# First feed-forward block by one Strassen step for the gate and up products of hidden chunks 1 to 21

### Which function is being tuned?

```python
D_MODEL, D_FF = 1024, 2816

def rms_norm(x, g):
    return x * lax.rsqrt(jnp.mean(x * x, axis=-1, keepdims=True) + 1e-6) * g

def swiglu(x, w_gate, w_up, w_down):
    return (jax.nn.silu(x @ w_gate) * (x @ w_up)) @ w_down

def encoder_layer(x, ...):
    h = x + 0.5 * rms_norm(swiglu(rms_norm(x, ff1_pre_g), ff1_w_gate, ff1_w_up, ff1_w_down), ff1_post_g)
    mix, rows = token_mixer(rms_norm(h, mix_pre_g), ...)
    h = h + rms_norm(mix, mix_post_g)
    h = h + 0.5 * rms_norm(swiglu(rms_norm(h, ff2_pre_g), ...), ff2_post_g)
    return rms_norm(h, final_g), rows
```

### Which lines change?

A chunk's gate and up weights (each 1024x128, cut into two halves of 512 rows) form a 2x2 block matrix A: A11 and A12 are the two halves of gate, A21 and A22 those of up. The input, 1024 rows by two tiles of 512 slots, is a 2x2 block matrix B. From chunk 1 on, A times B is computed by seven block products and not eight (the Winograd form): sums S1 to S4 of weight blocks, made by GpSimd for each chunk, and T1 to T4 of input blocks, made by VectorE once. All seven weight operands are split into high and low for each chunk, in one buffer each; the seven input blocks of these products stay split in SBUF. The products gather in four PSUM banks; ScalarE copies intermediate states of two of them out between products, and VectorE adds the copies to other banks.

A chunk is then 84 gate and up matmuls and 48 of a down slice that belongs to an earlier pair of chunks, set between the products (`STEADY`). Chunk 0 is by ordinary products while the input arrives, and the squares of the input are summed by 16 fp32 matmuls between these (4 before, after sums on VectorE and GpSimd). The input's buffer is given up; `xT` is read again, 4 MB, after the last block product. Constants, masks and the first past keys and values are loaded after the block and not at the start. In the diff, the helper names `product_n`, `high_n`, `low_n`, `add_n`, `copy_n`, `down_n` and `quarter_n` are counts of finished steps on a semaphore.

```diff
+BANK_X, BANK_Y, BANK_Z, BANK_V = 4, 5, 6, 7
+FIRST_BANK = {"g0": BANK_Z, "g1": BANK_X, "u0": BANK_Y, "u1": BANK_V}
...
+PRODUCT = {"A12": (BANK_Z, "B21"), "A11": (BANK_X, "B11"), "S1": (BANK_Y, "T1"), "S2": (BANK_X, "T2"), "S4": (BANK_Y, "B22"),
+           "S3": (BANK_X, "T3"), "A22": (BANK_V, "T4")}
+OPS = list(PRODUCT)
+
+STEADY = ["A12", "A11", "A22", 0, "S1", "S2", 1, "S4", "S3", 2, 3]
+HIGH_ORDER = ["A11", "A12", "A22", "S1", "S2", "S4", "S3"]
+LOW_ORDER = ["A11", "A22", "S1", "A12", "S2", "S4", "S3"]
+ADD_ORDER = ["S1", "S2", "S4", "S3"]
+COPY_ORDER = ["g0", "u1", "g1", "u0"]
...
+            def load_a11_a21(c):
+                if c > 1:
+                    sp.wait_ge(op_added, add_n(c - 1, "S3"))
+                    sp.wait_ge(op_ready, low_n(c - 1, "A11"))
+                elif c:
+                    sp.wait_ge(op_ready, 2)
+                sp.dma_start(flat(a_raw[:, 0, :, :]), half_of(wg1, c, 0)).then_inc(a11_in, 16)
+                sp.dma_start(flat(a_raw[:, 1, :, :]), half_of(wu1, c, 0)).then_inc(a21_in, 16)
...
+            def load_a22(c):
+                if c > 1:
+                    sp.wait_ge(product_done, product_n(c - 1, "A22"))
+                elif c:
+                    sp.wait_ge(op_hi_ready, FIRST_SPLITS.index("A22") + 1)
+                sp.dma_start(flat(op_sum[:, op_slot("A22"), :, :] if c else first_fp32("A22")), half_of(wu1, c, 1)).then_inc(a22_in, 16)
...
-            load_ff1(0)
+            load_a11_a21(0)
             sp.dma_start(gains[:], gains_d).then_inc(gains_in, 16)
+            for k in range(KH):
+                load_x(k)
+            load_a12(0)
+            load_a22(0)
+            for k in range(KH, KC):
+                load_x(k)
+            load_a11_a21(1)
+            sp.dma_start(lamv[:], lam_d).then_inc(lam_in, 16)
+            load_a12(1)
+            load_a22(1)
+            for c in range(1, HIDDEN):
+                n = c + 1
+                if n == HIDDEN:
+                    load_last_down(0)
+                    load_last_down(1)
+                    break
+                load_a11_a21(n)
+                if c == 1:
+                    load_down(n, 0)
+                    load_down(n, 1)
+                load_a12(n)
+                load_a22(n)
+                if c > 1:
+                    load_down(n, 0)
+                    load_down(n, 1)
+
+            sp.wait_ge(product_done, PRODUCTS)
             for k in range(KC):
-                sp.dma_start(resid[:, k, :], xT[k, :, :]).then_inc(x_in[k], 16)
-            load_ff1(1)
+                sp.dma_start(resid[:, k, tile(0)], xT[k, :, tile(0)]).then_inc(x_again[0], 16)
+            for j in range(2):
+                load_mix(("V", 0, j))
+            for k in range(KC):
+                sp.dma_start(resid[:, k, tile(1)], xT[k, :, tile(1)]).then_inc(x_again[1], 16)
+            sp.wait_ge(d1_full, Y_DONE + NT * KC)
+            load_mix(("K", 0))
+            load_mix(("Q", 0))
             sp.dma_start(cst[:], consts_d).then_inc(const_in, 16)
             sp.dma_start(keep[:], sb_keep_d).then_inc(const_in, 16)
-            sp.dma_start(lamv[:], lam_d).then_inc(lam_in, 16)
-            for n in range(2, RING):
-                load_ff1(n)
-            sp.dma_start(masks[:].rearrange("p a b c -> p (a b c)"), sb_masks_d).then_inc(masks_in, 16)
             sp.dma_start(kadd[:], past_k[0, :, :]).then_inc(kadd_in, 16)
             sp.dma_start(flat(vadd), past_v[0, :, :]).then_inc(vadd_in, 16)
-            for n in range(RING, len(FF1)):
...
+            def product(c, op):
+
+                pe.wait_ge(op_ready, low_n(c, op))
+                bank, block = PRODUCT[op]
+                if op == "S2":
+                    pe.wait_ge(copied, copy_n(c, "g0"))
+                elif op == "S3":
+                    pe.wait_ge(copied, copy_n(c, "g1"))
+                elif op == "S4":
+                    pe.wait_ge(copied, copy_n(c, "u1"))
+                elif c == 1:
+                    if op in ("A12", "A11"):
+                        pe.wait_ge(gate_done, 1 + int(op == "A11"))
+                    else:
+                        pe.wait_ge(h_done, 1 + int(op == "A22"))
+                elif op == "A11":
+                    pe.wait_ge(copied, copy_n(c - 1, "u0"))
+                else:
+                    pe.wait_ge(combined, 3 * (c - 2) + ("A12", "S1", "A22").index(op) + 1)
+                for k in range(KH):
+                    if c == 1:
+                        pe.wait_ge(op_lo_x, X_SPLIT_N[block, k])
+                    hi, lo = x_operand(block, k)
+                    last = split3(pe, ps[:, bank, :], op_hi[:, op_slot(op), k, :], op_lo[:, op_slot(op), k, :], hi, lo,
+                                  start=k == 0 and op in ("A11", "S1", "A12", "A22"), stop=k == KH - 1)
+                last.then_inc(product_done, 1)
...
+            def first_chunk():
+                pe.wait_ge(ones_ready, 1)
+                for k in range(KH):
+                    pe.wait_ge(op_lo_x, X_SPLIT_N["B12", k])
+                    for n, (part, op) in enumerate((("g", "A11"), ("u", "A21"))):
+                        if k == 0:
+                            pe.wait_ge(op_ready, n + 1)
+                        last = first_slice(part, op, 0, k)
+                    if k == KH - 1:
+                        last.then_inc(product_done, 1)
+                    input_sums([k])
+                input_sums(range(KH, KC))
+                pe.wait_ge(lam_prod, 1)
+                pe.matmul(bank_pairs[1][:, 0, 0:2], ones[0:HD, :], lamp[:], start=True, stop=True).then_inc(lam_sum, 1)
+                for n, (part, op) in enumerate((("g", "A12"), ("u", "A22"))):
+                    pe.wait_ge(op_ready, 2 + n + 1)
+                    for k in range(KH):
+                        if n == 0:
+                            pe.wait_ge(op_lo_x, X_SPLIT_N["B22", k])
+                        last = first_slice(part, op, 1, k)
+                    last.then_inc(product_done, 1)
+
+            def down_slice(c, i):
+
+                n, d = down_n(c, i), 4 * (c % 2) + i
+                if i == 0 and c % 2 == 0:
+                    pe.wait_ge(hl_done, NT * c)
+                if i % 2 == 0:
+                    pe.wait_ge(wd_ready, quarter_n(c, i // 2))
+                if n > 2:
...
-            for i in range(FF_ITERS):
-                ffn(i)
+            first_chunk()
+            for c in range(1, HIDDEN):
+                for item in program(c):
+                    if item in OPS:
+                        product(c, item)
+                    else:
+                        down_slice(c, item)
             last_out()
...
+            def op_high(c, op):
+
+                if op[0] == "S":
+                    act.wait_ge(op_added, add_n(c, op))
+                else:
+                    act.wait_ge({"A11": a11_in, "A12": a12_in, "A22": a22_in}[op], 16 * (c + 1))
+                if c > 1:
+                    act.wait_ge(product_done, product_n(c - 1, op))
+                elif op in ("S2", "S4"):
+                    act.wait_ge(product_done, 1)
+                act.activation(op_hi[:, op_slot(op), :, :], op_fp32(op), ACT.Copy).then_inc(op_hi_ready, 1)
+
+            def copy_out(c, part):
+
+                op = {"g0": "A11", "u1": "S1", "g1": "S2", "u0": "S3"}[part]
+                act.wait_ge(product_done, product_n(c, op))
...
+            def op_low(c, op):
+
+                dve.wait_ge(op_hi_ready, high_n(c, op))
+                if op in ("S1", "A22"):
+                    dve.wait_ge(op_added, add_n(c, "S2" if op == "S1" else "S1"))
+                elif op in ("S2", "A12"):
+                    dve.wait_ge(op_added, add_n(c, "S4"))
+                dve.tensor_tensor(op_lo[:, op_slot(op), :, :], op_fp32(op), op_hi[:, op_slot(op), :, :].bitcast(F32),
+                                  ALU.subtract).then_inc(op_ready, 1)
...
+            def gate_sum(c, t):
+
+                op, bank = (("A12", BANK_Z), ("S4", BANK_Y))[t]
+                g = h_part(c, f"g{t}")
+                dve.wait_ge(product_done, product_n(c, op))
+                dve.wait_ge(copied, copy_n(c, f"g{t}"))
+                dve.tensor_tensor(g, ps[:, bank, :], g, ALU.add).then_inc(combined, 1)
+                dve.wait_ge(combined, 3 * (c - 1) + t + 1)
+                dve.tensor_tensor(g, g, rstd[:, tile(t)], ALU.mult).then_inc(gate_done, 1)
+
+            def up_sums(c):
+
+                u0, u1 = h_part(c, "u0"), h_part(c, "u1")
+                dve.wait_ge(product_done, product_n(c, "A22"))
+                dve.wait_ge(copied, copy_n(c, "u0"))
+                dve.tensor_tensor(u1, u0, u1, ALU.add)
+                dve.tensor_tensor(u0, ps[:, BANK_V, :], u0, ALU.add).then_inc(combined, 1)
...
+            def add_down(c, i):
+
+                n, d = down_n(c, i), 4 * (c % 2) + i
+                bank = bank_pairs[d % 2]
+                dve.wait_ge(d1_full, n)
+                if n > KC:
+                    dve.wait_ge(y_done, n - KC)
```

(216 more changed lines are left out.)

511 lines of the change are left out of this document (297 added, 214 removed).

### What does the profiler show before the change?

How to read it: one execution, slowest core, us unless ns; L and a number is a source line. 1 busy time by engine, 2 the same in 40 slices (tenths; PEclk the granted TensorE clock), 3 DMA queues, 4 the chain that set the end, 5 groups by cost and what they waited for, 6 DMA issues and landing times.

```text
span 1253.9 us, 15260 instructions; the slowest of 8 cores (1241.8 to 1253.9 us)
## 1 busy us (share of the span) xinstructions
PE 1202.4 (96%) x6432; PEld 1035.3 (83%) x6432; DVE 650.8 (52%) x850; ACT 407.7 (33%) x633; POOL 222.2 (18%) x162
## 2 busy tenths in 40 slices
PE   6999999999999999999999978889999999879996
PEld 5788888888888888888888856778999888879996
DVE  6443534343434343434343387766655444578875
ACT  6312121212111111111121245545443422567762
POOL 2101010101000000000000147522423220312201
PEclk9999999999999999999999989999999989989998
DMA  8111111111021212121111110321313013388870
GB/s 257 39 46 51 51 51 51 51 39 55 24 68 34 67 34 67 34 66 36 51 51 51 51 34 1 116 57 41 99 40 100 6 38 103 108 251 273 261 257 18
DMA packets 29524, 98.06 MB, mean 78 GB/s; under 512 B 3600, under 2 KB 6032, under 8 KB 29328
## 3 DMA queue, kind: packets, MB, share of 16 engines
q1 hardware_dynamic: 29456, 97.08, 24.8%
HBM read 94.94 MB, written 2.13 MB: 77 GB/s over the span
## 4 chain that ended last, share of the span: by engine, by line
PE 86%; DVE 6%; issue 3%; ACT 2%; DMA 2%; POOL 1%; SPq 0%; DVEq 0%; ACTq 0%; POOLq 0%
PE ps L616 37%; PE ps L771 11%; PE ps L606 7%; PE ps L608 7%; PE ps L607 7%; PE ps L898 6%; PE ps L899 6%; PE ps L799 2%; PE ps L876 1%; PE ps L742 1%; DVE x L1461 1%; DMA raw<-w_v 1%; DMA resid<-xT 1%; DVE resid L1455 1%; DVE sq L1445 1%
## 5 line engine op out<-in xcount | busy, mean ns | idle before, releaser
L616 PE MATMUL ps<-x,wh 128*128 128x512 f32 x1376 | 368.3, 389 | 0.0
L616 PEld LDWEIGHTS ps<-x,wh 128*128 128x128 f32 x1376 | 258.2, 188 | 54.5 <-issue 0.5
L616 PE MATMUL ps<-x,wl 128*128 128x512 f32 x688 | 211.8, 389 | 0.0
L1054 ACT ACTIVATE wh<-raw 128x1024 fp32r<-128x1024 f32 x90 | 94.3, 1050 | 230.3 <-DMA raw<-wg 218.1
L1933 POOL TENSOR_TENSOR tmp<-tmp,rstd 128x512 f32<-128x512 f32 x44 | 56.5, 1306 | 621.8 <-ACT tmp L1106 621.8
L616 PEld LDWEIGHTS ps<-x,wl 128*128 128x128 f32 x688 | 129.1, 188 | 26.9
L1425 DVE TENSOR_TENSOR wl<-raw,wh 128x1024 fp32r<-128x1024 f32 x66 | 101.1, 1532 | 81.2 <-ACT wh L1054 81.2
L606 PE MATMUL ps<-hh,wh 128*128 128x512 f32 x352 | 137.3, 390 | 0.0
L608 PE MATMUL ps<-hh,wl 128*128 128x512 f32 x352 | 136.9, 389 | 0.0
L607 PE MATMUL ps<-hl,wh 128*128 128x512 f32 x352 | 136.9, 389 | 0.0
L1498 DVE TENSOR_TENSOR y<-ps,y 128x1024 f32<-128x1024 f32 x72 | 88.2, 1224 | 81.2 <-PE ps L608 78.8
(11 more groups left out here) (218 smaller groups left out, 1876.1 us busy)
## 6 DMA issues: line engine op xcount, KB each, us to landing
raw<-wg SPq DMA_DIRECT2D x44, 512.0 KB, 4.8
raw<-wu SPq DMA_DIRECT2D x44, 512.0 KB, 5.3
raw<-wd SPq DMA_DIRECT2D x44, 512.0 KB, 4.7
resid<-xT SPq DMA_DIRECT2D x8, 512.0 KB, 10.3
raw<-w_v SPq DMA_DIRECT2D x8, 512.0 KB, 4.7
raw<-w_k SPq DMA_DIRECT2D x8, 512.0 KB, 3.5
raw<-w_q SPq DMA_DIRECT2D x8, 512.0 KB, 4.2
raw<-w_o SPq DMA_DIRECT2D x8, 512.0 KB, 9.6
```

The costliest lines, as they stand in the source:

```text
L616: last = pe.matmul(bank[:, t, :], wa[:, slot, k, :], ra[:, k, tile(t)], start=(k == 0 and wa is wh and ra is xh), stop=(k == KC - 1 and wa ...
L1054: act.activation(wh[:, SLOT[piece], :, :], raw[:, SLOT[piece], :, :], ACT.Copy).then_inc(w_hi, 1)
```

### How long did it take before?

| what | value |
|---|---|
| time, median of 3 runs (lowest, highest) | 1355.85 us (1254.99, 1364.44) |
| the profiled execution: its own time, its span | 1255.89 us, 1253.9 us |
| spans of the 8 cores in it | 1241.8 to 1253.9 us |
| TensorE matmul busy | 1202.4 us (96%), 6432 matmuls |
| VectorE, ScalarE, GpSimd busy | 650.8 us (52%), 407.7 us (33%), 222.2 us (18%) |
| chain that ended last: TensorE, VectorE | 86%, 6% |
| chain, line 616 (gate and up of the first block); 606 to 608 (its down) | 37%; 7% each |
| DMA | 98.06 MB, 78 GB/s over the span |

### What happened to the run time?

The kernel now needs 1.4% less time.

The changed kernel takes 1236.78 us (median of 4 runs, 1235.53 to 1249.3). Its ratio to the kernel before is 0.9862, 95% interval 0.9843 to 0.988: it is faster by 1.4%, about 17 us. The profiled execution took 1235.77 us, its span 1234.0 us on core 4.

A forecast was written before the change was run, and what follows sets the result against it. TensorE alone was taken to set the pace in the first feed-forward block; -57 + 8 + 4 = -45 us from the lowest run, 1254.99 us, gave 1210 us, range 1190 to 1240.

The forecast's parts named there:

- -57 in the loop: First feed-forward block: 21 chunks each lose 12 of 96 gate and up matmuls, 252 x 0.227 = 57 us off the path.
- +8 at the start: Block's start: more fp32 matmuls, chunk 0 finished before chunk 1 gets its banks, input sums occupying VectorE; 8 us lost.
- +4 at the end: At the end: last chunk's hidden state, re-read input and later loads may cost some 4 us.
- 0.82 for faster by over 2%: Whole kernel: chance 0.82 of over 2% faster, 0.12 of within 2%, 0.06 of over 2% slower.
- without a gap: Loop: added VectorE 18 us, ScalarE 11 us and GpSimd 8 us all fit under a chunk's 29.9 us of matmuls.
- The strongest way to be slower: Loop: in-order VectorE misses a return per chunk; 3.5 us in each of 21 costs 74 us, near 1284 us; over 2% slower 0.06.
- is free as soon as its product ends and is wanted again a chunk later: Single-buffered operands: load, sum, high and low have over 20 us; tightest returns some 5 us; no gap expected in the loop.
- Sixteen fp32 matmuls in place of four: Block's start: 16 fp32 matmuls replace 4 that took 3.63 us; about 11 us more, part hidden while the input arrives.

### Why was the prediction right in direction and wrong in size?

The forecast was -45 us, by -57 in the loop, +8 at the start and +4 at the end; measured were about -17. The time lies in the forecast range, but the saving is less than half of the forecast, and 0.82 for faster by over 2% was misplaced. The main cause is the start of the block, which cost 35 us and not 8.

*The loop, right.* Taking 12 of 96 gate and up matmuls out of each of 21 chunks was forecast to be worth 0.227 us for each matmul, without a gap, though VectorE's work grows by half. The trace shows 884 matmuls in 200 us before and after. With 240 matmuls put back into the loop its end came 54.2 us later (240 x 0.227 = 54.5), and the one run took 55.2 us more. The strongest way to be slower, VectorE missing a return in each chunk, did not happen.

*The end, not told from its spread.* From the last down product to the end the cores took on average 3.2 us longer (538.8 against 535.6 us), forecast 4. But kernels with the same code behind the block took from 535.4 us (with the 240 matmuls put back) to 538.8 us there, so the agreement can be luck.

*The start, wrong: 35 us and not 8.* The loop saves 57.2 us, but on average over the cores the last down product starts only 22.0 us earlier (691.9 against 713.9 us), so 35.2 us went, 30.0 of them before chunk 2. Chunk 0 took 11.4, chunk 1 with the wait behind it 18.6. The step that failed is the sentence that each single-buffered operand "is free as soon as its product ends and is wanted again a chunk later", with over 20 us between, so that chunk 1 got nothing but a share of the 8 us. It holds from chunk 2 on. Chunk 1 has another order, with the product of A22 last, and the other engines prepare chunk 2 only after its results; so the operands made from A22 had to be loaded, summed and split while TensorE stood: 9.70 us of waiting and 2.6 us of matmuls at half clock behind it. Inside chunk 1, TensorE also waited 3.87 us for VectorE, which was still splitting sums of the input, with half clock behind that too.

Two edits show what chunk 1's order costs. With A22 moved to fifth place in it the loop ended 7.1 us earlier and the kernel took 1228.51 us; some 5 us of this was won inside chunk 1, whose long wait that product now fills, and 2.1 us of it in the wait before chunk 2. With the preparation in the order of the later chunks as well, the loop ended another 5.6 us earlier, and the wait before chunk 2 was 2.4 us on average. So 12.7 us of the 35.2 are a matter of order alone: some 5 us inside chunk 1, some 7.7 us in the hand-over to chunk 2.

*The squares, priced right but not hidden.* Sixteen fp32 matmuls in place of four were put at 11 us more, part of it hidden. On TensorE's timeline they did cost 10.9 us, and chunk 0 ended 11.4 us later. But summed in fp32r they freed only 3.4 us at the loop's end alone (4.0 with the hand-over mended). TensorE then waited for ScalarE's squares, so that the second half of chunk 0 began only 4.8 us earlier on average, and this half ran in part at half clock and ended 2.6 us earlier.

*What is left.* The three edits together bring the loop's end 16.7 us earlier, 691.9 to 675.2 us. Of the other 18.5 us, 8.5 are in chunk 0 (it ends at 47.4 us on average, 38.9 us in the kernel before), 5.4 in chunk 1 with the wait behind it, and some 4.6 behind. The traces name the later first matmul (2.0 us on average) and VectorE's list, busy for 33.3 of the 34 us from 33 to 67 us in the changed kernel; this part was read from the traces and not tried by an experiment, and its cause stays open. Whether all that was won in the block arrives at the end is open too. By the loop's end alone the ratio to the kernel before would be 0.976 with chunk 1's order mended and 0.973 with the squares in fp32r as well; measured were 0.9739 (0.9665 to 0.9814) and 0.9764 (0.9711 to 0.9818), and both intervals hold the expected number.

### What carries over to other kernels?

A change that speeds up a loop can lose in the first rounds what it wins in the others. Here the first round had another order than the loop, hence another distance between the end of a use and the next need, and single buffers turned that into a chain of load, sum and split on the path. So check the first round's returns one by one, not only the steady ones. When an engine's work at the start is cut, look at what stands right behind it. And when an edit gains what was expected, look in the trace where it gained: moving one product won more in the wait that it filled than in the wait for which it was moved.

### What was not expected of the hardware?

In the changed kernel a wait of 3.9 us or 9.7 us on TensorE was followed by about 13 matmuls 0.43 us apart, against 0.227 us: 2.6 us on top of each wait (on the other cores by 6 to 14 matmuls). The wait of 2.13 us in chunk 1 was followed by none on any core; but with chunk 2 prepared in chunk 1, waits of 2.19 to 2.28 us before chunk 2 were followed by nine on five of eight cores.

VectorE and GpSimd slow each other. The addition of two 128x512 tiles at line 1878 took 0.69 us in the changed kernel at 79.07 us, with GpSimd idle, and 1.79 us with A22 earlier, where GpSimd added from 76.21 us on:

```profile
79.07 0.69 DVE L1878 TENSOR_TENSOR hidden<-hidden 128x512 f32<-128x512 f32 x1 [4.27 <-PE ps L836]
```

```profile
76.24 1.79 DVE L1878 TENSOR_TENSOR hidden<-hidden 128x512 f32<-128x512 f32 x1 [2.00 <-ACT hidden L1344]
```

The Trainium skill (GPSIMD Engine Reference, section Specifications) says that GpSimd shares its SBUF interfaces with VectorE, with contention for VectorE operations with two SBUF inputs; these two rows agree. Where VectorE began first, it kept its 0.69 us, and GpSimd's additions from 83.21 and 85.13 us, shown above, took 1.78 us, against 1.26 us at 81.82 us:

```profile
83.19 0.69 DVE L1769 TENSOR_TENSOR op_lo<-op_sum,op_hi 128x512 fp32r<-128x512 f32 x1 [2.82 <-POOL op_sum L2414]
85.10 0.69 DVE L1769 TENSOR_TENSOR op_lo<-op_sum,op_hi 128x512 fp32r<-128x512 f32 x1 [1.22 <-POOL op_sum L2414]
```

In the loop all eight cores of the changed kernel held a granted clock of 1.00 (200 to 660 us). Behind the block, with chunk 2 prepared in chunk 1, core 1 had 0.79 from 740 to 800 us and 0.81 from 800 to 850 us, where core 2 of the same die had 0.97 and 1.00. Why is not known; since pairs of cores with a like mean clock (0.962 to 0.968) were seen with the kernel before on that chip, the block's earlier end is not shown to do it.
